# Own part of a hybrid decoder layer: scan three groups later, history weights scaled as they land, WB from WT by a permutation matmul

### What does this kernel compute?

```python
z = rmsnorm(x, norm_mix_g) @ w_in            # 2048 -> ssm 1024 | u 1024 | v 1024
a_bar = exp(lam * dt); b_bar = (a_bar - 1) / lam * b
states = scan(h -> a_bar * h + b_bar u)      # over all positions
y = gelu(Re(c states) + d * u)               # ssm
a = y * sigmoid(y @ glu_w + glu_b)
b = gelu(u) * (W_s layernorm(gelu(v)) + b_s) # per chunk of 128, causal
x = x + concat(rmsnorm(a), rmsnorm(b)) @ w_out
x = x + relu(rmsnorm(x) @ w_up) ** 2 @ w_down
y = rmsnorm(x)
```

### Which lines change?

It does these things. (1) Angles are kept in turns: the quotient is a rounding alone, there is no clamp, and the sine's scale is one turn; `hangles` has two operations for four. (2) P has two planes; WB is no longer computed by pool but is WT with its two halves of partitions exchanged: TensorE multiplies WT by a permutation (16 matmuls of 128 x 512 in passes 3 to 6, into the v blocks' banks) and act copies it out in eight parts. (3) pool waits for the rows' way to DRAM alone, and loads x0 first, then the weights, then x1 to x7 as they come free; the row broadcasts wait for the last part of the weights. (4) dve's order is wscale(j) and four wt, for j = 0 to 3, with tree(1) behind wscale(3); passes 0 and 1 are computed together in four parts of 16 matmuls, each behind its wscale; the sum for piece 0 is taken on TensorE from the unfolded squares. (5) hangles, trig and eh come in rounds behind pieces 1 to 6. (6) Every step of the scan comes three groups later; wuv[1] and wuv[3] lie where the squares were, zv where Eh was; wuv[1] is loaded after the last tree, wuv[3] in one piece after chain 1. (7) gsum runs three steps behind with four buffers, the last ones behind the first two groups of the projection.

```diff
 def sp(e):
+            e.wait_ge(s_w[3], 16)
             for i in range(8):
                 if i >= 3:
                     e.wait_ge(s_Eh, i - 2)
 def pool(e):
             e.wait_ge(s_BH, 16)
-            e.wait_ge(s_lrow[2], 16)
-            e.wait_ge(s_trow[2], 16)
+            e.wait_ge(s_row, 32)
+            e.dma_start(out=xr[0], in_=xp_d[0]).then_inc(s_xr[0], 16)
             for j in range(4):
                 e.dma_start(out=Wssm[:, 4 * j:4 * j + 4, :], ...).then_inc(s_w[j], 16)
-                if j == 2:
-                    e.dma_start(out=xr[0], in_=xp_d[0]).then_inc(s_xr[0], 16)
-            for n in range(1, 4):
+            for n in range(1, 8):
                 piece(n)
-            e.wait_ge(s_P, 1)
-            e.wait_ge(s_Bb, 1)
-            e.wait_ge(s_row, 32)
-            for i in range(16):
...
-                e.tensor_tensor(out=WB[:, gs], in0=v4(u1H), in1=v4(u2H), op=ALU.add).then_inc(s_WB, 1)
...
-            e.wait_ge(s_vb, 112)
-            e.wait_ge(s_UW, 16)
-            e.wait_ge(s_Ea, 128)
+            e.wait_ge(s_tree, 31)
             e.dma_start(out=wuv[1], ...)
...
-            for q in range(3):
+            for q in range(2):
                 chain(q)
             e.wait_ge(s_uv, 16)
-            for hf in range(2):
-                e.dma_start(out=wuv[3][:, 8 * hf:8 * hf + 8, :], ...).then_inc(s_wuv[3], 16)
-                if hf == 0:
-                    chain(3)
+            e.dma_start(out=wuv[3], ...).then_inc(s_wuv[3], 16)
+            for q in range(2, 4):
+                chain(q)
 def pe(e):
+            def wbp(i):
+                e.wait_ge(s_WT, 2 * i + 2)
+                if i:
+                    e.wait_ge(s_WB, i)
+                for h in range(2):
+                    o = e.matmul(bank[4 + h], lhsT=permb, rhs=WT[:, 8 * i + 4 * h:8 * i + 4 * h + 4]..., start=True, stop=True)
+                o.then_inc(s_wp, 1)
...
+                if k == 0:
+                    for j in range(4):
+                        e.wait_ge(s_wsd, 4 * j + 4)
+                        for c2 in range(2):
+                            for h in range(2):
+                                for kk in range(4 * j, 4 * j + 4):
+                                    i = e.matmul(bank[2 * c2 + h], ..., start=(kk == 0), stop=(kk == 15))
+                            if j == 3:
+                                i.then_inc(s_z, 1)
+                        if j == 0:
+                            ssum(0)
+                if k < 2:
+                    continue
...
                     if h == 0:
+                        if 3 <= k < 7:
+                            wbp(2 * k - 6)
...
+                if 3 <= k < 7:
+                    wbp(2 * k - 5)
...
-                if 11 <= n <= 26:
-                    yst(n - 11)
-                if 10 <= n <= 25:
-                    xst(n - 10)
-                if 2 <= n <= 17:
-                    sst(n - 2)
-                if 1 <= n <= 16:
-                    ust(n - 1)
+                if 14 <= n <= 29:
+                    yst(n - 14)
+                if 13 <= n <= 28:
+                    xst(n - 13)
+                if 5 <= n <= 20:
+                    sst(n - 5)
+                if 4 <= n <= 19:
+                    ust(n - 4)
...
-                    if ng:
-                        gsum(ng - 1)
+                    if ng >= 3:
+                        gsum(ng - 3)
 def act(e):
-            trig([htrig(i) for i in range(3)])
             square(0)
             square(1)
...
-                evict(2 * n)
-                square(n + 2)
-                evict(2 * n + 1)
-                if n == 1:
-                    trig([htrig(i) for i in range(3, 6)])
-                if n == 3:
-                    trig([htrig(i) for i in range(6, 8)])
+                for k in (2 * n, 2 * n + 1):
+                    if 3 <= k < 7:
+                        wbe(2 * k - 6)
+                    evict(k)
+                    if 3 <= k < 7:
+                        wbe(2 * k - 5)
+                    if k % 2 == 0:
+                        square(n + 2)
+                if n in (1, 3, 5):
+                    trig([htrig(i) for i in range(3 * (n // 2), min(3 * (n // 2) + 3, 8))])
...
-                if ng >= 2:
-                    e.wait_ge(s_gss, ng - 1)
-                e.activation(out=sqg[ng % 2], ...)
+                if ng >= 4:
+                    e.wait_ge(s_gss, ng - 3)
+                e.activation(out=sqg[ng % 4], ...)
 def dve(e):
-                V(e.tensor_scalar(out=k_.bitcast(I32), in0=x, scalar1=1.0 / TWO_PI, ...))
+                V(e.tensor_scalar(out=k_.bitcast(I32), in0=x, scalar1=1.0, ...))
                 mine()
-                V(e.scalar_tensor_tensor(out=x, in0=k_.bitcast(I32), scalar=-TWO_PI, in1=x, ...))
-                mine()
-                return e.tensor_scalar(out=x, in0=x, scalar1=math.pi, scalar2=-math.pi, op0=ALU.min, op1=ALU.max)
+                return e.scalar_tensor_tensor(out=x, in0=k_.bitcast(I32), scalar=-1.0, in1=x, op0=ALU.mult, op1=ALU.add)
...
-            for i in range(3):
-                hangles(i)
-            wt(0)
-            wt(1)
-            for i in range(3):
-                eh(i)
-            wscale(0)
...
-            wscale(3)
-            tree(0)
-            tree(1)
+            for j in range(4):
+                wscale(j)
+                if j == 3:
+                    tree(1)
+                for i in range(4 * j, 4 * j + 4):
+                    wt(i)
...
-                if n == 1:
-                    for i in range(3, 6):
-                        hangles(i)
-                if n == 2:
-                    for i in range(3, 6):
-                        eh(i)
-                if n == 3:
-                    for i in range(6, 8):
-                        hangles(i)
-                if n == 4:
-                    for i in range(6, 8):
-                        eh(i)
+                if n in (1, 3, 5):
+                    for i in range(3 * (n // 2), min(3 * (n // 2) + 3, 8)):
+                        hangles(i)
+                if n in (2, 4, 6):
+                    for i in range(3 * (n // 2) - 3, min(3 * (n // 2), 8)):
+                        eh(i)
```

More of the change, by code:

```diff
@@ L158, in build @@
         gate = [A(32 + i, 512) for i in range(2)]
-        sqg = [A(34 + i, 512) for i in range(2)]
+        sqg = [A(o_, 512) for o_ in (34, 35, 38, 39)]
         gy = [A(36 + i, 512) for i in range(2)]
@@ L513, in ssum @@
             def ssum(n):
-                e.wait_ge(s_tree, n + 1)
                 if n:
+                    e.wait_ge(s_tree, n)
                     e.wait_ge(s_rcA, n)
+                else:
+                    e.wait_ge(s_sq, 1)
+                    for cc in range(2):
+                        for kk in range(16):
+                            i = e.matmul(bank[7][:, cc:cc + 1], lhsT=sqr[0][:, 2048 * cc + 128 * kk:2048 * cc + 128 * kk + 128], rhs=ones_bf[:, 0:1], start=(kk == 0), stop=(kk == 15))
+                    i.then_inc(s_ssq, 1)
+                    return
                 for cc in range(2):
@@ L732, in pe @@
                     fold()
-                if n >= 13 and n % 2 == 1 and n <= 27:
-                    ytr((n - 13) // 2)
+                if n >= 16 and n % 2 == 0 and n <= 30:
+                    ytr((n - 16) // 2)
             def gsum(ng):
@@ L740, in gsum @@
                 e.wait_ge(s_gs, ng + 1)
-                e.matmul(bank[6 + h], lhsT=ones_bf[:], rhs=sqg[ng % 2], start=(m == 0), stop=(m == 7)).then_inc(s_gss, 1)
+                e.matmul(bank[6 + h], lhsT=ones_bf[:], rhs=sqg[ng % 4], start=(m == 0), stop=(m == 7)).then_inc(s_gss, 1)
             for m in range(8):
@@ L807, in pe @@
                 if j == 0:
+                    gsum(13)
+                    gsum(14)
+                if j == 1:
                     gsum(15)
@@ L1108, in dve @@
             tt(lr_, are, dt_, ALU.mult)
-            tt(th_, aim, dt_, ALU.mult)
+            V(e.scalar_tensor_tensor(out=th_, in0=aim, scalar=1.0 / TWO_PI, in1=dt_, op0=ALU.mult, op1=ALU.mult))
             mine()
```

136 lines of the change are left out of this document (58 added, 78 removed).

### Where does the old version spend its time?

One profiled execution on the slowest core, in us unless ns is written; L12 is line 12 of the kernel. 1 busy time (PEld: TensorE's weight loads), 2 busy tenths in 40 slices (PEclk: granted clock), 3 DMA queues, 4 the chain that ended last, 5 costly groups with the idle time before them and its releaser, 6 DMA issues.

```text
span 1948.2 us, 26058 instructions; the slowest of 8 cores (1928.7 to 1948.2 us)
## 1 busy us (share of the span) xinstructions
PE 1709.5 (88%) x8776; PEld 815.7 (42%) x8776; DVE 896.2 (46%) x2902; ACT 535.3 (27%) x656; POOL 393.9 (20%) x538
## 2 busy tenths in 40 slices
PE   0358987989998899577999999999999999999995
PEld 0123433444445546333444444444444444444442
DVE  8795676766657357725433124311332123311337
ACT  3326253445433227434262100011001110011111
POOL 4170001666400024712610000000000000000000
PEclk9988998999999999899999999999999999999998
DMA  7733323544462653443393444444444444444304
GB/s 132 137 65 65 57 53 71 115 90 108 101 120 49 109 114 103 83 76 153 65 172 66 76 77 78 77 78 78 78 76 76 76 76 76 76 76 76 55 1 173
DMA packets 46705, 169.67 MB, mean 87 GB/s; under 512 B 6064, under 2 KB 7536, under 8 KB 41200
## 3 DMA queue, kind: packets, MB, share of 16 engines
q0 software_dynamic: 28512, 124.66, 37.3%
q1 hardware_dynamic: 18064, 43.34, 7.1%
HBM read 275.57 MB, written 17.07 MB: 150 GB/s over the span
## 4 chain that ended last, share of the span: by engine, by line
PE 72%; DVE 13%; ACT 6%; issue 4%; DMA 2%; POOL 1%; SPq 1%; DVEq 0%; ACTq 0%; POOLq 0%
PE PA L783 34%; PE PB L783 16%; PE PA L590 12%; PE PA L624 3%; ACT arena L894 3%; DVE arena L1216 3%; DVE arena L1081 2%; PE PA L596 2%; PE PA L757 1%; DMA arena<-tabE 1%; DVE arena L1273 1%; DVE PB L1081 1%; PE PB L790 1%; PE PB L541 1%; POOL arena L492 1%
## 5 line engine op out<-in xcount | busy, mean ns | idle before, releaser
L783 PE MATMUL PA<-arena 128*128 128x512 bf16 x3152 | 698.1, 380 | 4.2 <-DMA arena<-slabs 2.1
L590 PE MATMUL PA<-arena 128*128 128x512 bf16 x1792 | 411.2, 388 | 90.3 <-DVE arena L1209 80.3
L783 PEld LDWEIGHTS PA<-arena 128*128 128x128 bf16 x3152 | 308.6, 98 | 377.2 <-issue 10.2
L783 PE MATMUL PB<-arena 128*128 128x512 bf16 x1456 | 323.7, 379 | 0.0
L590 PEld LDWEIGHTS PA<-arena 128*128 128x128 bf16 x1792 | 175.1, 100 | 297.3 <-issue 109.6
L1251 DVE SCALAR_TENSOR_TENSOR arena<-PB,arena 128x128 bf16<-128x128 f32 x896 | 193.8, 285 | 100.0 <-PE PB L541 99.6
L479 POOL DMA_DIRECT2D arena<-slabs x144 | 76.2, 535 | 788.1 <-PE PA L783 518.4
L1525 DVE TENSOR_TENSOR arena<-arena 128x512 bf16<-128x512 bf16 x128 | 54.4, 425 | 380.6 <-ACT arena L1055 380.5
L783 PEld LDWEIGHTS PB<-arena 128*128 128x128 bf16 x1456 | 142.5, 98 | 171.8
L1055 ACT ACTIVATE arena<-PA 128x512 bf16<-128x512 f32 x86 | 51.3, 597 | 467.7 <-PE PA L783 467.7
L624 PE MATMUL PA<-arena 128*128 128x512 bf16 x512 | 120.2, 391 | 17.4 <-DVE arena L1273 17.4
(11 more groups left out here) (207 smaller groups left out, 1330.6 us busy)
## 6 DMA issues: line engine op xcount, KB each, us to landing
arena<-slabs POOLq DMA_DIRECT2D x144, 512.0 KB, 5.6
arena<-xp POOLq DMA_DIRECT2D x32, 1024.0 KB, 10.1
arena<-xT SPq DMA_DIRECT2D x16, 512.0 KB, 10.4
yT<-arena SPq DMA_DIRECT2D x32, 256.0 KB, 2.7
tab<-arena SPq DMA_DIRECT2D x8, 768.0 KB, 7.7
arena<-w_uv POOLq DMA_DIRECT2D x3, 2048.0 KB, 15.4
arena<-tab SPq DMA_DIRECT2D x8, 768.0 KB, 4.5
arena<-rowt SPq DMA_DIRECT2D x16, 256.0 KB, 9.8
```

The source lines that it names most:

```text
L590: i = e.matmul(bank[2 * (k % 2) + h], lhsT=xr[n % 4][:, 2048 * cc + 128 * kk:2048 * cc + 128 * kk + 128], rhs=Wssm[:, kk, 512 * h:512 * h ...
L783: i = e.matmul(bank[tail_bank(G)], lhsT=lhs(k), rhs=rhs[k][:, 512 * th:512 * th + 512], start=(k == 0), stop=(k == len(rhs) - 1))
```

### What were the times without the change?

| what | us |
|---|---|
| median of 3 executions | 1950.9 (1949.52 to 1951.01) |
| the profiled execution | 1949.72 |
| its span, first to last instruction, slowest core | 1948.2 |
| spans of the eight cores | 1928.7 to 1948.2 |
| TensorE busy | 1709.5 (88%) |
| VectorE, ScalarE, GpSimd busy | 896.2, 535.3, 393.9 |

### Faster or slower?

New time over old: 0.9586, so faster.

The changed kernel takes 1874.39 us at the median (1872.21 at the lowest) where the kernel before, beside it, took 1951.01: a ratio of 0.9586 with a 95% interval of 0.9567 to 0.9605. That is faster, by 76.6 us at the medians. The ratio is of fast executions alone, since one of the five on either side (1999.13 and 2025.96 us) was in a slower state; the quotient of the medians given is 0.9607, that of the fast ones 0.9602, and by the ratio the gain would be 81 us. The forecast was 1852. Its range of 1838 to 1876 holds the result, close to its upper end: 99 us of gain were forecast and 77 came. The profiled execution took 1875.21 us with a span of 1873.4 on its slowest core (1862.4 to 1873.4 over the eight).

What follows compares the result with a forecast made beforehand. TensorE was taken to end the kernel, with what could be won lying in its waits ahead of 902.87 us. Terms -53.2 + 4 - 3 - 24.6 - 23.5 + 1.3 = -99.0 gave 1852 us, range 1838 to 1876.

Steps and rivals of the forecast that it cites:

- First matmul: Start: TensorE's first matmul near 31 us, in four bursts.
- Pass 2: Start: pass 2 at 67 us, after VectorE works through scalings and WT blocks and TensorE ends passes 0 and 1.
- Pass 6: End of the start: pass 6 at 96.5 us against 149.67, 53 us less (94 to 110).
- Passes 6 to 15: Moved angle rounds delay VectorE's v block reads: net +4 us (0 to +12), 92 against 87.95.
- (d): Rival: late row loads of rounds 2 and 3 make TensorE wait; slower from 33 us a round, 1972 at 40; chance 0.02.
- Pass 16 to the own part: R and F tables and E8 lose operations in front of TensorE's waits: -3 us (0 to -5).
- Own part: To the GLU's first mix: waits for wuv[3] and P1P2 go, pool bounds; mix at 165 us, 24.6 less (161 to 172).
- GLU: With gsum three groups later, 22.8 us of waits go: 54.1 to 30.6 us (30 to 35), 23.5 less.
- Rest: After the GLU: sums end two groups later, so reciprocals and first evictions come later, +1.3 us (0 to +4).
- (a): Rival: three sine rounds each hold rc and TensorE 10 to 15 us, 30 to 45 more: 1882 to 1897; chance 0.09.
- (b): Rival, own part: layer norm later, mix at 172 or later: 1860 to 1872; chance inside the forecast's 0.80.
- (c): Rival, start: WT blocks hold scalings, last quarter begins at 78 us, 16 more: 1868; chance inside the forecast's 0.80.

Runs made afterwards that it cites:

- e6_rows: Changed kernel with the layer norm's two row loads issued ahead of the fourth chain instead of behind it: own part 167.3 us.
- e7_wt: Changed kernel with all 16 WT blocks behind the four scalings and tree(1): pass 2 at 60.9 us, pass 6 15 us later, kernel slower.
- e3_scan: Changed kernel with the scan's steps three groups earlier, as before the change: own part 185.8 us, ratio 0.9694 against 0.9605 for the changed kernel.
- e10_all: Changed kernel with permutation products spread, Eh before trees in two pairs, wuv[3] scaled before scan work, norm's rows before fourth chain: 1865.84 us, ratio 0.9531.
- e8: Changed kernel without permutation products, ScalarE copying WB straight from WT with rows not swapped: pass 6 at 94.7 us, ratio to the kernel before 0.9562.

### Why the forecast held, and where it was off

The sign was right, and so were the mechanisms of the start up to pass 2 and of the GLU, and what held P1P2; 24 us of the forecast gain of 99 did not come in the profiled executions (74.8 by the spans).

- **First matmul** 31 forecast, 32.05 measured, in four bursts. **Pass 2** 67 forecast, 67.72 measured. Right, and by the path named: VectorE works through from the first scaling (starts at 30.23, 40.40, 50.56, 60.72), and the last ends at 62.4 where 61.5 to 62 was forecast.
- **Pass 6**: 96.5 forecast, 106.46 measured. The step that failed is "small waits for the copy of WB by ScalarE some 0.5". The prediction had the sine round behind pass 3 and the products up to pass 6, but it did not ask which copy the product behind pass 4 waits for. It measured 5.75 us and 2.1 for the slow matmuls. A second term was short: the prediction took five or six matmuls of products ahead of pass 6, 1.3 us, but they are six products of two matmuls each, 2.6. 43.2 us instead of 53.2.
- **Passes 6 to 15**: +4 forecast, +9.8 measured on the slowest core; from sum to sum, as in the table, +8.3 on that core (96.5 against 88.2) and +4.8 at the median of the cores. The mechanism named, angle rounds that hold VectorE's reads, was part of it (the 5.6 at L1270, in pass 13 as forecast). The step that was mis-sized is the arrival of the rows of round 2, which the prediction had only in rival (d): 4.5 + 1.4 us on the cores that wait for them.
- **Pass 16 to the own part**: -3 forecast, -1.3 measured on that core, +2.2 and -1.3 at the medians of two executions. Nothing that can be told from no change.
- **Own part**: 165 forecast, 169.2 measured. The step that failed is the end of the groups alone, forecast at 148: TensorE reached the GLU at 164.3. GpSimd was named as the bound, and it is one of two that end together: with the norm done 6.7 us earlier in e6_rows the mix still came at 167.3. That 165 lay near the result was therefore in part luck. On GpSimd's side the terms were near. The chain started at 108.2 (107.8 forecast) and the norm took 40.3 (40.5); the chain with its last step took 12.5 instead of 11.5 (it had taken as long before), an issue 0.6, and the rows landed 7.3 us after their issue instead of 5. The 10 us that TensorE was to wait for the norm and the glu loads were waits ahead of that: they are 4.1 for wuv[3]'s scaling, 5.0 for scan products slowed by the norm, 1.8 for ScalarE's ytr copy and only 1.2 for the norm itself.
- **Its size in the sum**: before, the own part was 174.5 to 190.7 us by core, and the profiled core had 189.6. After, all eight lie within 167.4 and 169.3. The gain is 20.4 us on the slowest cores and 13.3 at the median.
- **GLU**: -23.5 forecast, -23.7 measured. **Rest**: +1.3 forecast, +4.1 measured; the wait at the first slab group is 4.0 where it was 2.0, the rest lies in a region that the change doesn't edit.

The rivals: (a) is out at its price of 10 to 15 us a round: the longest wait on rc is 4.5 us. But a sign that the prediction gave of being wrong did come, sine rounds that show as waits of TensorE: 5.75 us for the copy behind the first round and 4.5 for rc behind the second. (b) did not come: the mix was at 169.2, not at 172 or later, the rows took 7.3 us and not 10.6, and GpSimd was not slowed (40.3 against 40.5). Nor did its opposite, the mix at 153, since the groups were not done by then. (c) has its mechanism shown by e7_wt (6 us at pass 2), but the last scaling ended at 62.4, not 78. (d) has its place too, with up to 9 us of waiting for rows by core; it needed 33 a round.

### What carries over to other kernels?

When an operation is put into TensorE's stream with a copy behind it, list for each buffer it reuses what stands ahead of that copy in the copying engine's queue: here one of eight copies stood behind a sine round and cost more than all the new matmuls (5.75 us and a restart against 3.5). Where a wait is worked away, look for the path that ends just behind it; two edits worth next to nothing alone gave 4 us together. And when the metric is the slowest core, read a stage on all cores before pricing it: part of a gain may be that the cores come to agree.

### Hardware that I had not expected

- VectorE's 8 scalings of 128x512 bf16 (L1292) took 2.18 us alone and 11.50 and 6.03 during GpSimd's layer norm in e3_scan; the scan products (L1398, two at a time) went from 0.76 to 4.60 us. The norm's steps took 2.11 to 2.30 us there, so it was VectorE that waited. By the Trainium skill (SBUF — State Buffer, "Who interferes with whom") tensor_scalar can enter a two-port mode, and such an operation and one of GpSimd lock each other out for a whole instruction; for the scalings these rows agree.
- An issue of GpSimd can take longer beside such scalings, but most don't. On core 7 it began 1.9 us into 16 scalings, took 2.50 us and ended at 650.30, just behind the last of them (650.17). On the seven other cores of the same execution it began 0.7 us into the same 16 scalings and took 0.57. What makes the difference is not shown. The first of these rows is GpSimd's, the second VectorE's:

```profile
647.80 2.50 POOL L438 DMA_DIRECT2D arena<-w_uv  x1 [79.31 <-DMA arena<-tab]
```

```profile
645.89 4.28 DVE L1292 TENSOR_SCALAR arena<-arena,t_colsv 128x512 bf16<-128x512 bf16 x16
```

- By the prediction's estimate the Trainium skill's rule on descriptors (SBUF — State Buffer, "SBUF: two separate sides") would have made the first loads up to 2 us later. They were issued in 0.53 us each and x0 was there at 22.67, just past the 20 to 22 forecast: beside VectorE's small fp32 operations the trace shows no delay of an issue.
- TensorE's pause of 89.95 to 95.70 has a price behind it: the granted clock is 1.00 (2.4 GHz) before, and 0.61 at the mean of 96.50 to 102.00, so mostly the level of 1.2 GHz. 16 matmuls took 5.75 us there and 3.62 before: 2.1 us. In e10_all the pause at that place was 2.30 us (94.57 to 96.87), and its price not much lower: a granted clock of 0.69 at the mean of 96.87 to 102.40, and 5.30 us for the 16 matmuls.
